# Opening two groups of weight places earlier in the load queue of a decoder layer

## The chip, the cores and the metric

The kernel runs on all 8 cores of one Trainium2 chip. Each core computes 64 of the 512 tokens; nothing is exchanged between cores, and each core reads every weight from memory for itself. The metric is device time in microseconds (us) of the slowest core. A core has TensorE (PE, matrix products; PEld is its loading of weights), VectorE (DVE), ScalarE (ACT), GpSimd (POOL) and SyncE (SP). SP computes nothing here: it issues DMAs, one after the other, in program order.

## The reference

One decoder layer with 1024 features: a half-step SwiGLU feed-forward, a mixer and a second half-step SwiGLU, each closed by a layer norm of `ALPHA * x + result`. The mixer projects the normed tokens with one matrix `w_in` and sums three gated branches:

```
q   = rms_norm(c_q)  @ mla_w_uq      # latent attention: 8 heads, 64 + 32 rotary
kv  = rms_norm(c_kv) @ mla_w_ukv     # keys (64 per head) and values (64 per head)
o_fox = causal softmax(fq, fk, fv) with a cumulative log-forget bias
o_mem = softmax(mq @ mk) @ mv        # 256 memory tokens, 4 heads of 128
merged = g0*(o_mla @ w_br_mla) + g1*(o_fox @ w_br_fox) + g2*(o_mem @ w_br_mem)
x = layer_norm(ALPHA*x + merged @ w_out);  x = layer_norm(ALPHA*x + 0.5*swiglu_ffn(x))
```

All numbers are 32-bit floats.

## The kernel before, in words

**Blocks and uses.** The host cuts all weights into blocks of 128 partitions x 1024 floats (512 KB; a few are 384 KB) and stores them in the order in which TensorE uses them. The list `FROM` holds 254 uses, numbered n = 0 to 253; `USED[name]` is the number of the first use of a step. Every finished use raises one counter, `w_used`, in that order.

**Steps.** After the first feed-forward (ending with `dn1`, uses 90 to 111) the list `STEPS` sets TensorE's order in the mixer. What matters here is the stretch `g1_1, V1, uK0 .. uK3, uV0 .. uV3, L2, g2_0, ..., fk0, ..., g2_1, ..., fk1, ..., br0, ..., fk2, fk3, fv_0, ..., fv_3, ..., br1, ..., br2`. L, T and V stand for scores, turned probabilities and values of a pair of heads; pairs 0 and 1 are those of memory, 2 to 5 of the latent branch, 6 to 9 of the forgetting branch. `g` are gate columns, `br` the branches' output matrices. Then come `out` (176 to 183), the second feed-forward `a0, b0, a1, b1, a2, b2` (184 to 231) and `dn2` (232 to 253).

**Places.** Each block is loaded into a place of 4 KB per partition. Places have a letter for their region: `s0` to `s5` are free throughout; `r` from LATE on; `e0` to `e5` lie where the latent rows (`craw`, `ckhi`, `cklo`, `kf`, `fsum`, `fneg`) stand during the mixer; `m0`, `m1` lie on the memory keys `mk` and values `mv`; `a` and `x` lie on the token rows, on `Kmla` and `Vmla`, and on the split tokens x1hi and x1lo. `raw_places(n)` says which places are open to use n, and `oldest` takes the one whose former block was used the longest ago (never used counts as oldest). Both run on the host when the program is built: place and predecessor of every block are fixed.

**The load queue.** `load(n)` on SP handles the blocks in the order of their use (lines 548 to 573). At some numbers n it waits until a region is free: `V1` finished (`pv_done` 2) and the latent rows used up (`uV3` emptied, both rotations, four small rows `f_rows` and the rotary keys `k_rope` written) at E_FREE = 170; the sixth pair's values at A_FREE = 180; the four `fv` blocks at X_FREE = 191 and every second number after (line 566). Then it waits until the former block of its place is used (line 572), and issues (line 573). All waits are in one queue: a block that must wait holds up every later one.

**Other DMAs.** POOL issues `Kmla<-kf`, 512 KB from on-chip memory to on-chip memory (the rotary part of the latent keys, copied to eight heads; semaphore `k_rope`, line 633), when the rotation of the keys is done; L2 waits for it. Behind it POOL issues two small rows of the forgetting branch (lines 636 and 637) that complete `f_rows`.

**Before a use**, blocks of `fk`, `fv` and some others are split in a high and a low part by ACT (line 659) and DVE (line 944), in the steps that `PREPARE` names; `g`, `br`, `out` and the second feed-forward use the block as it is (line 1360).

Of the kernel before, what the change touches and what calls it, by code (L numbers as in the profile page):

```python
# [117 lines left out]
FROM, USED, USES = [], {}, {}  # L118
# [30 lines left out]
def last_of(name):  # L149
    return USED[name] + USES[name] - 1  # L150
# [78 lines left out]
def layer_program(nc, xT, x, memT, positions, weights, consts, mask_in, seen_in, ones_in, gate_bias, q_norm, kv_norm,  # L229
                  forget_bias, ln1_g, ln1_b, ln2_g, ln2_b, ln3_g, ln3_b, out):  # L230
    with ExitStack() as ctx:
# [131 lines left out]

        K_FREE, V_FREE = USED["cq"] + 1, USED["cq"] + 15
        A_FIRST, K_LAST = USED["cq"] + 24, USED["g1_0"]
        E_FREE, A_FREE, X_FREE, P_FREE = USED["uK0"] + 24, USED["uK0"] + 34, USED["fv_3"] + 24, USED["a2"]

        def named(letter, count, first=0):
            return [f"{letter}{i}" for i in range(first, count)]
# [3 lines left out]
        def raw_places(n):  # L373

            if n in PAIR_OF:
                i, part = PAIR_OF[n]
                if part in "cd":
                    return [f"r{1 + i % 2}" if part == "c" else f"d{i % 2}"]
                return [f"x{4 + (part == 'b')}" if i == 0 else f"s{2 * ((i - 1) % 3) + (part == 'b')}"]
            if USED["mk0"] <= n <= USED["mv3"]:  # L380
                return named("h", 2)
            places = named("s", 6)
            if n < LATE:
                return places
            places += named("r", 4)
            if n < USED["cq"] or n >= E_FREE:
                places += named("e", 6)
            elif n < USED["ckv0"]:
                places += named("e", 6 if n < USED["mq"] else 5 if n < USED["mq"] + 4 else 4)
            if USED["cq"] <= n < USED["mq"] + 4:  # L390
                places += named("g", 1)
            if K_FREE <= n < K_LAST:
                places += named("k", 2)
            if USED["cq"] <= n < USED["fv_0"]:
                places += named("u", 1)
            if V_FREE <= n < USED["fv_0"]:
                places += named("v", 1)
            if n >= V_FREE:
                places += named("q", 2)
            if E_FREE <= n < USED["a0"]:  # L400
                places += named("m", 2)
            if n >= P_FREE:
                places += named("p", 2)
            if USED["cq"] <= n < USED["uK0"]:
                places += ["a5"]
            if A_FIRST <= n < USED["uK0"]:
                places += named("a", 5)
            if n >= A_FREE:
                places += named("a", 6)
            for j in range(4):  # L410
                if n >= X_FREE + 2 * j:
                    places += [f"x{j}", f"x{4 + j}"]
            if n >= X_FREE + 8:
                places += named("q", 4, 2)
            return places
# [21 lines left out]
        def sem(name):  # L437
            return ctx.enter_context(nc.semaphore(name))
# [27 lines left out]
        pv_done, o_ev = sem("pv_done"), sem("o_ev")  # L466
# [28 lines left out]
        def wait_emptied(eng, g):  # L495

            if g == "out":
                eng.wait_ge(n2_v, 5)
            else:
                eng.wait_ge(ev_vec if g in BY_VECTOR else ev_act, EMPTIED[g])  # L500

        def raw_of(n):
            return RAW[raw_place[n]][:, 0:WIDTH.get(n, 1024)]
# [11 lines left out]
        def first_blocks(eng, i):  # L515

            cols = slice(FIRST_PIECES[i][0] * P, FIRST_PIECES[i][1] * P)
            eng.dma_start(RAW_FIRST[:, :, cols], weights[0:FIRST, :, cols].rearrange("n p c -> p n c")
                          ).then_inc(first_in[i], 16)
# [23 lines left out]
        @blk.sync  # L543
        def _(sp):
            def load(n):
                if n == LATE:
                    sp.wait_ge(w_used, USED["dn1"])
                if n == K_FREE:
                    sp.wait_ge(hs_lo, 8)
                    sp.dma_start(lng[:], ln1_g.partition_broadcast(P)).then_inc(ln1_in, 16)  # L550
                    sp.dma_start(lnb[:], ln1_b.partition_broadcast(P)).then_inc(ln1_in, 16)
                elif n == V_FREE:
                    sp.wait_ge(w_used, last_of("dn1") + 1)
                elif n == A_FIRST:
                    sp.wait_ge(t_done, NT)
                elif n == E_FREE:

                    sp.wait_ge(pv_done, 2)
                    wait_emptied(sp, "uV3")
                    sp.wait_ge(rot, 8)  # L560
                    sp.wait_ge(f_rows, 16 * 4)
                    sp.wait_ge(k_rope, 16)
                elif n == A_FREE:
                    sp.wait_ge(pv_done, 6)
                elif n in range(X_FREE, X_FREE + 8, 2):
                    sp.wait_ge(w_used, USED["fv_0"] + (n - X_FREE) // 2 + 1)
                elif n == X_FREE + 8:
                    sp.wait_ge(w_used, last_of("fv_3") + 1)
                elif n == P_FREE:
                    sp.wait_ge(pv_done, len(PAIRS))  # L570
                if raw_before[n] >= 0:
                    sp.wait_ge(w_used, raw_before[n] + 1)
                sp.dma_start(raw_of(n), weights[FROM[n], :, 0:WIDTH.get(n, 1024)]).then_inc(w_raw[raw_place[n]], 16)

            xk = xT.rearrange("(k p) n -> p k n", p=P)
            for i, (k, k_end) in enumerate(CHUNKS):
                sp.dma_start(xstage[:, k:k_end, :], xk[:, k:k_end, :]).then_inc(x_in[i], 16)
                if i != 1:
                    first_blocks(sp, PIECE_OF[i])
            early = LOADS.index(USED[f"pa{PLAIN + 1}"])  # L580
            for n in LOADS[:early]:
                load(n)
            sp.dma_start(cst[:], consts).then_inc(c_in, 16)
            sp.dma_start(mask[:], mask_in).then_inc(k_in, 16)
            with nc.allow_non_contiguous_dma(reason="small per-feature parameters"):
                sp.dma_start(params[:, 0:KQ], q_norm.rearrange("(c p) -> p c", p=P)).then_inc(k_in, 16)
                sp.dma_start(params[:, KQ:KQ + KKV], kv_norm.rearrange("(c p) -> p c", p=P)).then_inc(k_in, 16)
                sp.dma_start(params[0:HEADS, 5:6], forget_bias.rearrange("(p a) -> p a", a=1)).then_inc(k_in, 16)
            sp.dma_start(seen[0:HEADS, :], seen_in.partition_broadcast(HEADS)).then_inc(tab_in, 16)
            late = LOADS.index(USED["dn1"] + 14)  # L590
            for n in LOADS[early:late]:
                load(n)
                if n == USED[f"pb{PLAIN + 1}"]:
                    sp.dma_start(memstage[:], memT.rearrange("(k p) n -> p k n", p=P)).then_inc(mem_in, 16)
                if n == USED[f"pb{PLAIN + 2}"]:
                    sp.wait_ge(w_used, FIRST)
                    sp.dma_start(pos[NOPE:QK_MLA, :], positions.partition_broadcast(ROPE)).then_inc(tab_in, 16)

            for t in range(NT):
                sp.dma_start(X[:, t, :], x[t * P:(t + 1) * P, :]).then_inc(xt_in[t], 16)  # L600
            for n in LOADS[late:]:
                load(n)
            sp.wait_ge(n3_v, 8)
            sp.dma_start(out[:, 0:NB], x3[LOW, :]).then_inc(y_out, 16)
            sp.wait_ge(y_out, 16 * 2)
# [1229 lines left out]
def build_program():  # L1835
    nc = bass.Bass("TRN2", target_bir_lowering=False)

    def given(name, shape, dt=F32):
        return nc.dram_tensor(name, shape, dt, kind="ExternalInput").ap()

    layer_program(
        nc, given("xT", (D, S)), given("x", (S, D)), given("memT", (D, M)), given("positions", (S,), I32),
        given("weights", (BLOCKS, P, 1024)), given("consts", (P, CONSTS)), given("mask", (P, S)),
        given("seen", (S,)), given("ones", (HEADS, S)), given("gate_bias", (3 * D,)), given("q_norm", (QL,)),
        given("kv_norm", (KVL,)),
        given("forget_bias", (HEADS,)), *[given(f"ln{i}_{p}", (D,)) for i in (1, 2, 3) for p in "gb"],
        nc.dram_tensor("out", (OWN, D), F32, kind="ExternalOutput").ap())
    return nc
# [29 lines left out]
```

## Time and profile before

| | us |
|---|---|
| time before, median of 3 runs (lowest, highest) | 623.43 (623.26, 623.79) |
| profiled execution, its own time | 617.39 |
| span of its slowest core, core 6 | 615.8 |
| spans of the other seven cores | 609.7 to 614.8 |
| PE busy on core 6 | 594.2 (96%) |
| DVE, ACT, POOL busy | 309.7, 237.5, 61.4 |
| read from HBM by core 6 | 118.96 MB, 194 GB/s over the span |

A busy share averages over stages with different limits: the first feed-forward is made of split products in which a block costs TensorE much time, the second feed-forward uses a block once for 64 tokens. The profile is that of the slowest core, 6; "core 5" below is the same execution seen on another core. Times in rows count from the first instruction of the core.

### The profile page before, as it was taken

To read this page: it belongs to the slowest core of one execution; us is meant where nothing else is said; L and a number is where in the kernel's file an instruction comes from. 1 tells how busy PE (TensorE), PEld (TensorE's weight loads), DVE (VectorE), ACT (ScalarE), POOL (GpSimd) and SP (SyncE) were. 2 spreads that over 40 slices of the span, in tenths; PEclk is the share of its full clock that TensorE was granted. 3 is DMA by queue.
4 is the path that set the end of the run, shared out by engine and by line. 5 is a ranking of instruction groups with operands and counts; after the bars stand their busy time and mean duration, and the time that the engine had idled before them with its cause. 6 is when DMAs were issued, how large, how long until landed. Compare 5 with 4: busy or idle time off the path is not lost.

```text
span 615.8 us, 10339 instructions; the slowest of 8 cores (609.7 to 615.8 us)
## 1 busy us (share of the span) xinstructions
PE 594.2 (96%) x3619; PEld 461.9 (75%) x3619; DVE 309.7 (50%) x464; ACT 237.5 (39%) x357; POOL 61.4 (10%) x45
## 2 busy tenths in 40 slices
PE   6999999999999999999999999999999999989985
PEld 5889999999999999988888877475655875433421
DVE  3778977788778988421111137725834243120001
ACT  4545545554465655553332221325535323110010
POOL 0000000000000000245444440000110000010000
PEclk8999999999999999999999999999999999989999
DMA  8773143334223243279961220999588996999993
GB/s 207 236 245 136 35 129 146 104 129 147 69 70 137 71 138 109 98 200 320 315 241 49 69 103 2 306 301 364 185 266 250 329 360 200 318 308 318 332 327 153
DMA packets 37842, 120.43 MB, mean 196 GB/s; under 512 B 4768, under 2 KB 7984, under 8 KB 37792
## 3 DMA queue, kind: packets, MB, share of 16 engines
q1 hardware_dynamic: 36768, 117.25, 58.1%
q0 software_dynamic: 944, 2.40, 1.7%
q8 instruction: 30, 0.49, 0.3%
q14 instruction: 20, 0.16, 0.1%
q10 hardware_dynamic: 80, 0.13, 0.1%
HBM read 118.96 MB, written 0.26 MB: 194 GB/s over the span
## 4 chain that ended last, share of the span: by engine, by line
PE 90%; DMA 4%; DVE 2%; issue 1%; ACT 1%; SPq 1%; POOL 0%; DVEq 0%; ACTq 0%; POOLq 0%
PE ps L1413 31%; PE ps L1469 19%; PE ps L1342 13%; PE ps L1360 13%; PE ps L1637 4%; DMA raw_p<-weights 3%; PE ps L1399 2%; PE ps L1370 2%; PE ps L1665 1%; DMA raw_first<-weights 1%; PE ps L1614 1%; PE ps L1622 1%; PE ps L1675 1%; PE ps L1706 1%; PE ps L1569 1%
## 5 line engine op out<-in xcount | busy, mean ns | idle before, releaser
L1413 PE MATMUL ps<-T_hi,whi 128*128 128x256 f32 x304 | 86.0, 283 | 0.0
L1413 PE MATMUL ps<-T_lo,whi 128*128 128x256 f32 x304 | 86.0, 283 | 0.0
L659 ACT ACTIVATE whi<-raw_s 128x1024 fp32r<-128x1024 f32 x57 | 60.2, 1058 | 33.6 <-PE ps L1413 23.2
L1413 PE MATMUL ps<-xhi,whi 128*128 128x256 f32 x228 | 64.6, 283 | 0.2 <-DVE h L1036 0.2
L1413 PE MATMUL ps<-xlo,whi 128*128 128x256 f32 x228 | 64.5, 283 | 0.0
L1413 PE MATMUL ps<-xhi,wlo_s 128*128 128x256 f32 x216 | 61.1, 283 | 0.0
L944 DVE TENSOR_TENSOR wlo_s<-raw_s,whi 128x1024 fp32r<-128x1024 f32 x46 | 56.2, 1223 | 9.0 <-ACT whi L659 7.4
L1413 PEld LDWEIGHTS ps<-T_hi,whi 128*128 128x128 f32 x304 | 58.4, 192 | 0.0
L1413 PEld LDWEIGHTS ps<-T_lo,whi 128*128 128x128 f32 x304 | 58.4, 192 | 0.0
L954 DVE TENSOR_TENSOR hlo<-h,hhi 128x512 fp32r<-128x512 f32 x22 | 16.0, 726 | 82.6 <-ACT hhi L675 82.6
L1469 PE MATMUL ps<-whi,hhi 128*128 128x512 f32 x176 | 54.6, 391 | 0.7 <-DVE wlo_s L944 0.4
L614 POOL TENSOR_TENSOR wlo_s<-raw_s,whi 128x1024 fp32r<-128x1024 f32 x11 | 26.9, 2459 | 283.2 <-ACT whi L659 283.2
L1469 PE MATMUL ps<-whi,hlo 128*128 128x512 f32 x176 | 54.2, 389 | 0.0
L1413 PEld LDWEIGHTS ps<-xhi,whi 128*128 128x128 f32 x228 | 43.7, 192 | 0.6 <-issue 0.4
L1413 PEld LDWEIGHTS ps<-xlo,whi 128*128 128x128 f32 x228 | 43.7, 192 | 0.2
L1413 PE MATMUL ps<-T_hi,wlo_r 128*128 128x256 f32 x152 | 43.0, 283 | 0.0
L1413 PEld LDWEIGHTS ps<-xhi,wlo_s 128*128 128x128 f32 x216 | 41.4, 192 | 0.0
L675 ACT ACTIVATE hhi<-h 128x512 fp32r<-128x512 f32 x22 | 13.9, 630 | 64.0 <-PE ps L1469 64.0
L1469 PEld LDWEIGHTS ps<-whi,hhi 128*128 128x128 f32 x176 | 32.7, 188 | 7.8 <-issue 1.2
L1469 PEld LDWEIGHTS ps<-whi,hlo 128*128 128x128 f32 x176 | 33.0, 188 | 6.9
L1469 PE MATMUL ps<-wlo_s,hhi 128*128 128x512 f32 x96 | 29.6, 390 | 0.0
L659 ACT ACTIVATE whi<-raw_r 128x1024 fp32r<-128x1024 f32 x25 | 26.5, 1059 | 7.6 <-PE ps L1413 6.9
(371 smaller groups left out, 1173.2 us busy)
## 6 DMA issues: line engine op xcount, KB each, us to landing
raw_s<-weights SPq DMA_DIRECT2D x78, 512.0 KB, 5.0
raw_e<-weights SPq DMA_DIRECT2D x28, 512.0 KB, 14.2
raw_r<-weights SPq DMA_DIRECT2D x24, 512.0 KB, 15.2
raw_a<-weights SPq DMA_DIRECT2D x15, 512.0 KB, 15.3
raw_x<-weights SPq DMA_DIRECT2D x13, 512.0 KB, 11.5
raw_q<-weights SPq DMA_DIRECT2D x13, 512.0 KB, 10.6
raw_h<-weights SPq DMA_DIRECT2D x8, 512.0 KB, 3.6
raw_a<-weights SPq DMA_DIRECT2D x6, 384.0 KB, 15.0
```

What stands on the lines that cost most here:

```text
L614: nc.gpsimd.tensor_tensor(parts_of(n)[1][:], RAW[raw_place[n]][:], parts_of(n)[0][:].bitcast(F32), ALU.subtract).then_inc(w_lo_pool, 1)
L659: nc.scalar.activation(parts_of(n)[0][:], RAW[raw_place[n]][:], ACT.Copy).then_inc(w_hi, 1)
L675: return nc.scalar.activation(dst, src, ACT.Copy)
L944: nc.vector.tensor_tensor(parts_of(n)[1][:], RAW[raw_place[n]][:], parts_of(n)[0][:].bitcast(F32), ALU.subtract).then_inc(w_lo_vec, 1)
L954: return nc.vector.tensor_tensor(dst, src, hi.bitcast(F32), ALU.subtract)
L1342: ins = mm(ps[:, bank, 0:width], weights_of(w, P)[:, k, :], xp[:, k, :], start=k == 0 and i == 0, stop=k == KD - 1 and i == 2)
L1360: ins = mm(ps[rows, bank, 0:width], lhs[:, k, :], raw_of(n)[:, half * width:(half + 1) * width], start=fresh and k == 0, stop=k == (chunks ...
L1370: ins = mm(ps[rows, bank, 0:width], lhs[:, 2 * i + half, :], raw_of(n)[:, half * width:(half + 1) * width], start=i == 0, stop=i == len(ns ...
L1399: ins = mm(ps[:, 6 + kb, :], mp[:, 2 * j + k, kb * P:(kb + 1) * P], weights_of(w, NB)[:, k, :], start=j == 0 and k == 0 and i == 0, stop=j ...
L1413: ins = mm(zone(bank), w_k, xp[:, k, :], start=fresh and k == 0 and i == 0, stop=k == KD // 2 - 1 and i == 2, skip_group_check=not fresh)
L1469: ins = mm(ps[:, 2 * t + half, :], hp[:, f % RING, t * P:(t + 1) * P], w[:, half * NB:(half + 1) * NB], start=start and i == 0, stop=stop ...
L1637: ins = mm(ps[:, BANK[f"fv{t}"], :], xp[:, 2 * j + kk, t * P:(t + 1) * P], weights_of(w, NB)[:, kk, :], start=j == 0 and kk == 0 and i == ...
```

## The change

Use 157 (`fk1`) becomes M_FREE = USED["uK0"] + 11, where SP waits for the values of the second memory pair, and from there on m0 and m1 are open (before: from 170). E_FREE moves from 170 to USED["uK0"] + 19 = 165, and with it the other four of its waits and the places e0 to e5.

```
+        M_FREE = USED["uK0"] + 11
-        E_FREE, ... = USED["uK0"] + 24, USED["uK0"] + 34, USED["fv_3"] + 24, USED["a2"]
+        E_FREE, ... = USED["uK0"] + 19, USED["uK0"] + 34, USED["fv_3"] + 24, USED["a2"]
...
-            if E_FREE <= n < USED["a0"]:
+            if M_FREE <= n < USED["a0"]:
                 places += named("m", 2)
...
+                elif n == M_FREE:
+                    sp.wait_ge(pv_done, 2)
                 elif n == E_FREE:
-                    sp.wait_ge(pv_done, 2)
                     wait_emptied(sp, "uV3")
                     sp.wait_ge(rot, 8)
                     sp.wait_ge(f_rows, 16 * 4)
                     sp.wait_ge(k_rope, 16)
```

Since the places are dealt out by the same rule, the places from use 157 on change. In brackets stands the use that must be over before the block can be loaded ("-": none but the wait of the region):

| uses | before | after |
|---|---|---|
| 157, 158 (fk1, br0.0) | r0 (g1_1.1), r3 (g1_1.2) | m0 (-), m1 (-) |
| 159, 160, 161 (br0.1 to .3) | r2 (g1_1.3), r1 (uK0.0), s0 (uK0.1) | r0 (g1_1.1), r3 (g1_1.2), r2 (g1_1.3) |
| 162, 163, 164 (fk2, fk3, fv_0) | s2 (g2_0.0), v0 (g2_0.1), q0 (g2_0.2) | r1 (uK0.0), s0 (uK0.1), s2 (g2_0.0) |
| 165 to 170 (fv_1 to fv_3, br1.0 to .2) | q1, s1, s4, s3, s5 (g2_0.3, fk0, g2_1.0 to .2), e0 (-) | e0 to e5 (-) |
| 171 to 175 (br1.3, br2) | e1 to e5 (-) | q0, q1, s1, s4, s3 (g2_0.2, g2_0.3, fk0, g2_1.0, g2_1.1) |
| 176 to 179 (out.0 to .3) | m0, m1 (-), r0 (fk1), r3 (br0.0) | s5 (g2_1.2), m0 (fk1), m1 (br0.0), r0 (br0.1) |
| 186 to 190 (a0.2 to .6) | r2, r1, s0, s2, q0 (br0.1, .2, .3, fk2, fv_0) | r3, r2, r1, s0, s2 (br0.2, .3, fk2, fk3, fv_0) |
| 212 (b1.4) | r0 (out.2) | s5 (out.0) |

Of all other uses the predecessor is the same as before.

## Rows read from the trace of the kernel before

**Rows 1.** Waits of PE, core 6: releaser, us in total, times, longest.
```profile
PE ps L1360 <- DMA raw_e<-weights: 1.6, 3, 0.8
PE ps L1675 <- DVE prob L1273: 0.9, 1, 0.9
...
PE ps L1360 <- DMA raw_a<-weights: 0.4, 2, 0.2
PE ps L1360 <- DMA raw_r<-weights: 0.4, 2, 0.2
PE ps L1360 <- DMA raw_p<-weights: 0.3, 2, 0.2
```

**Rows 2.** Busy time by stretches, core 6: length, PE to POOL, clock, DMA share, GB/s.
```profile
431.00:447.00 16.00, 16.00 (x86) 11.03 (x88) 13.07 (x21) 8.58 (x15) 2.63 (x5) 1.00 0.57 179
447.00:460.00 13.00, 12.11 (x71) 6.95 (x68) 5.40 (x10) 2.95 (x7) 1.11 (x3) 1.00 0.92 282
460.00:473.00 13.00, 12.86 (x82) 7.49 (x82) 7.02 (x11) 7.61 (x14) 0.00 (x0) 1.00 0.80 233
473.00:508.00 35.00, 35.00 (x180) 25.50 (x176) 11.21 (x16) 12.34 (x21) 0.00 (x0) 1.00 0.97 337
...
512.00:518.00 6.00, 6.00 (x41) 3.85 (x42) 2.65 (x5) 1.97 (x4) 0.00 (x0) 1.00 0.25 58
518.00:600.00 82.00, 76.28 (x407) 29.81 (x403) 9.58 (x22) 11.15 (x22) 2.04 (x4) 0.98 1.00 318
```

**Rows 3.** Timeline of SP, core 6: start, length, line, DMA, count.
```profile
433.31 12.92 SPq L573 DMA_DIRECT2D raw_r<-weights  x4
...
464.69 3.38 SPq L573 DMA_DIRECT2D raw_e<-weights  x6
468.12 1.73 SPq L573 DMA_DIRECT2D raw_m<-weights  x2
...
495.02 21.26 SPq L573 DMA_DIRECT2D raw_x<-weights  x8
```

**Rows 4.** Waits of SP from 425 to 520 us, core 6.
```profile
SPq L566 <- PE ps L1637: 17.1, 3, 6.2
```

**Rows 5.** Timeline of PE, core 6: start, length, line, tiles.
```profile
434.77 0.64 PE L1693 MATMUL ps<-probT,mv 128*64 128x64 f32 x16
...
446.44 1.08 PE L1665 MATMUL ps<-Kmla,Qmla 96*64 96x512 f32 x4
...
515.01 0.39 PE L1637 MATMUL ps<-whi,x1lo 128*128 128x512 f32 x1
...
607.78 1.08 PE L1360 MATMUL ps<-raw_p,hidden_turned 128*64 128x512 f32 x4 [0.16 <-DMA raw_p<-weights]
```

**Rows 6.** The tile Kmla, core 6: durations in ns, starts, time to landing.
```profile
L633 POOL DMA_DIRECT2D Kmla<-kpe_and_forget x1: 630/630/630, 439.4 to 439.4; - x1
...
DMA to landing us min/median/max: 4.7/4.7/4.7
```

**Rows 7.** The tile Kmla, core 5.
```profile
L1665 PE MATMUL ps<-Kmla,Qmla x16: 592/604/643, 444.1 to 464.0; 96*64 96x512 f32 x16
...
L633 POOL DMA_DIRECT2D Kmla<-kpe_and_forget x1: 627/627/627, 436.9 to 436.9; - x1
...
DMA to landing us min/median/max: 6.9/6.9/6.9
```

**Rows 8.** Weight loads (line 573) issued from 425 to 436 us, core 6.
```profile
L573 SPq DMA_DIRECT2D raw_r<-weights x3: 328/328/1376, 433.3 to 435.0; - x3
...
DMA to landing us min/median/max: 5.0/5.5/5.8
```

**Rows 9.** Weight loads (line 573) issued from 425 to 520 us, core 6.
```profile
DMA to landing us min/median/max: 4.1/11.3/18.6
```

**Rows 10.** Timeline of POOL, and of ACT at fk1's split, core 6.
```profile
445.50 0.51 POOL L637 DMA_DIRECT2D Qfox<-forget_sum  x1
...
463.86 1.04 ACT L659 ACTIVATE whi<-raw_r 128x1024 fp32r<-128x1024 f32 x1
```

More of the change, by code:

```diff
@@ L365, in layer_program @@
         A_FIRST, K_LAST = USED["cq"] + 24, USED["g1_0"]
-        E_FREE, A_FREE, X_FREE, P_FREE = USED["uK0"] + 24, USED["uK0"] + 34, USED["fv_3"] + 24, USED["a2"]
+        M_FREE = USED["uK0"] + 11
+        E_FREE, A_FREE, X_FREE, P_FREE = USED["uK0"] + 19, USED["uK0"] + 34, USED["fv_3"] + 24, USED["a2"]
         def named(letter, count, first=0):
```

## The prediction, made before the result was known

> **What bounds the kernel now.** I read the waits of TensorE first. Over the whole span no wait on a weight load stands in the mixer: all nine belong to line 1360's raw_e, raw_a, raw_r and raw_p, 1.6 + 0.4 + 0.4 + 0.3 = 2.7 us, and the timeline puts the last at 607.78 us, in the last blocks of `dn2` [rows 1, 5]. The longest wait that touches the changed stretch is 0.9 us at a turning of probabilities, on VectorE [rows 1]. So between the values of the second memory pair (434.77) and the end of `fv_3` (515.01 + 0.39 = 515.40) [rows 5] TensorE is the bound, and loads are hidden.
>
> Second view: the same time by stretches. The DMA engines are idle for 43% of 431 to 447 (16 x 0.43 = 6.9 us), 8% of 447 to 460 (1.0 us) and 20% of 460 to 473 (2.6 us), then nearly full to 508, nearly empty from 512 to 518 (share 0.25), and full from 518 to 600 at 318 GB/s [rows 2]. The last stretch is bound by transfers: in it TensorE only catches up with the loads, as the nine waits show.
>
> Third view: the load queue's own waits and issues. The eight x loads go out between 495.02 and 516.28, and line 566 waits 17.1 us in three pieces for the `fv` steps [rows 3, 4]. The last pair therefore leaves when `fv_3` is over, and at that moment load number 197 is at the head of the queue. Behind it lie 57 blocks: 41 of 512 KB and the 16 of a2 and b2 of 384 KB, 27.8 MB, which at 318 GB/s take 87.4 us [rows 2]. From 515.40 to the last product's end (607.78 + 1.08 = 608.86) are 93.5 us [rows 5]: these 87.4, the way of the first block, and the last block's landing and use. So the end stands at "end of fv_3 + 93.5 us", whatever was loaded before.
>
> **The change part by part.**
> *Uses 157 to 161.* Before, the first three raw_r loads left at 433.3 to 435.0 and a fourth at 433.31 + 12.92 - 0.33 = 445.90, after `uK0` was used [rows 3, 8]. Now 157 waits for the second memory pair's values, 434.77 + 0.64 = 435.41 [rows 5]. It leaves 2.1 us later than before; 158 to 161 need nothing but blocks that are over by then and follow at about 0.33 us or a little more each, two of them some 9 us earlier than before. Added on the queue: one wait that was there already, now thirteen numbers sooner. Nothing behind it is in a hurry: `fk1` is split only at 463.86 [rows 10], and even with the longest landing time of the stretch, 18.6 us [rows 9], it would be there at 435.5 + 18.6 = 454.1. Cost 0; without the cover it would be at most the 2.1 us.
>
> *Uses 165 to 170.* The six e loads left from 464.69 on [rows 3]. Their condition is complete earlier: the last of the small rows is issued at 445.50 [rows 10], the last latent value product ends before the first latent scores at 446.44 [rows 5], and in the queue they now come behind 164, which waits for the first block after those scores. They leave at about 449, some 15 us earlier. If the small rows landed late, all later loads would wait with them, but none of those is used before `fk2`, more than 20 us on. *Uses 171 to 176* follow the predecessors that held up 165 to 169 before, and leave between 450 and 466. *177 and 178* now need `fk1` and `br0.0` and leave 4 to 6 us later than the raw_m loads at 468.12 [rows 3]; *189* waits for fk3 instead of fk2, some 6 us. These are `out` and `a0` blocks, used after 530. Cost 0 for all, covered by that distance.
>
> *What the earlier loads are worth.* They fill idle DMA time, at most 6.9 + 1.0 + 2.6 = 10.5 us of it [rows 2], and the engines will be idle so much longer before 512. But no TensorE wait of that stretch was on a load, 191 to 200 wait for `fv` as before, and from 197 on only 212 has another predecessor (out.0 in place of out.2), inside a full queue. So the 57 blocks start at the same time: gain 0. What is late next is what was late before, the two last x loads.
>
> *The one transfer that the new loads can hit* is POOL's copy of the rotary keys, 512 KB over the same sixteen engines. On core 6 it leaves at 439.4 and lands 4.7 us later, at 444.1, and the scores that need it start at 446.44 [rows 5, 6]: room for a copy of 446.4 - 439.4 = 7.0 us. On core 5 it leaves at 436.9, takes 6.9 us and lands at 443.8; the scores start at 444.1, so there is hardly any room left [rows 7]. Its neighbours are the raw_r loads, which land 5.0 to 5.8 us after issue [rows 8]; three were ahead of the copy, now it is five. The trace has no copy with five loads ahead, so I bound it. Below: 4.7 us as on core 6, cost 0; a gain is excluded, as the scores can't start before the products in front of them. Above: the copy stands as a sixth block at the end of the line. The first of the five lands at 435.5 + 5.0 = 440.5, and at 524 KB / 318 GB/s = 1.65 us per block [rows 2] the sixth does at 440.5 + 5 x 1.65 = 448.8, 2.3 us too late. I take core 5's 6.9 us, the nearest row with other loads under way: 0.
>
> [...]
>
> *Sum.* Against the profiled execution's own 617.39 us (a span of 615.8 and 1.6 around it) the change is 0 + 0 + 0 = 0, so 617.4. The median of the runs shown is 623.43, 6.0 us or 1.0% above that execution; I carry the difference over unchanged: 623.4.
>
> **The rivals.**
> *A. The copy comes late (slower).* The five loads are ahead of the rotary copy; if it takes longer than 7.0 us from issue, the first latent scores wait, and since TensorE is the bound from there to `fv_3` and the loads of the tail hang on `fv_3`, each us of it reaches the end. Price 0 to 2.3 us, so 623.4 to 625.7; where it is over 1.25 us, about 625.1. For it: core 5 has 0.1 us to spare. Against it: core 6 has 2.3, and the slowest core sets the time.
>
> *B. The queue was not empty (faster).* In the profiled execution the loads before 191 are through by 512 [rows 2]. The timed runs are 6.0 us longer; if that is slower transfers, spread over the 65 us from 447 to 512 and the 93.5 us of the tail, it is 6.0 x 65 / 158 = 2.5 us more on the first part, and the tail would start behind a rest of the old loads. The change takes this rest away: at most 2.5 us, less what the first x block needs to get going anyway; I put 1.5 to 2.0, so about 621.7. For it: the engines were 0.97 busy up to 508, so a small slowdown reaches `fv_3`. Against it: nothing in the profile says where the 6.0 us lie.
>
> *C. The change doesn't do what it says.* If the small rows land late behind the five loads, the e loads move by less than 15 us. Price 0 either way: 623.4.
>
> **How the numbers follow.** A measurement of this kernel can tell about 0.2%, 1.25 us, from no change. The forecast (nothing reaches the end) gets 0.52, C 0.04; A 0.24, of which 0.21 over the bound (0.03 below it, no change that can be told); B 0.20. That makes faster 0.20, same 0.59, slower 0.21. The likeliest case by itself runs from 622.8 to 624.0. The range takes in B's 621.7 and most of A's 625.7: 621.6 to 625.3.
>
> **What would show it.** Right: raw_m loads at about 435.5 and raw_e at about 449 in the load queue's timeline; DMA shares above 0.8 in 431 to 473 and lower ones from 490 to 512; line 566 still waiting about 17 us; the scores on Kmla without a wait before them; again 93.5 us from the end of `fv_3` to the last product. Wrong for A: idle time of TensorE before line 1665 at Kmla, released by a DMA, and a copy of over 7 us. Wrong for B: fewer or shorter waits on raw_e, raw_a, raw_r and raw_p at the end, with that distance below 93.5 us. The whole argument falls if the changed kernel's TensorE reaches the end of `fv_3` at another time for a reason that is not the copy.

## The result, and the profile after

The changed kernel took 632.17 us (median of 4 runs, 629.18 to 643.36) beside 623.35 us (623.10 to 623.79) for the kernel before: a ratio of 1.0139, interval 1.0106 to 1.0172. Slower, outside the predicted range, at rival A's place and above its price. In part of the runs, of either kernel, the mean granted clock of a pair of cores or of half the chip was lower (in 8 of 19 of the kernel before on one chip 0.81 to 0.95, beside 0.976 to 0.995 on the other cores), in the traces by long stretches at 0.81, and where that hits one kernel more than the other, the ratio holds more than the change. So the reading goes by stretches of single cores.

First the waits of TensorE over the whole span on the slowest core of the profiled execution, core 5 (releaser, us in total, times, longest):

```profile
core 5 of [0, 1, 2, 3, 4, 5, 6, 7], span 633.3 us
PE ps L1666 <- DMA Kmla<-kpe_and_forget: 5.4, 1, 5.4
...
PE ps L1361 <- DMA raw_p<-weights: 0.3, 2, 0.2
...
PE ps L1361 <- DMA raw_a<-weights: 0.2, 1, 0.2
```

A line that did not exist before is now the longest: the scores on `Kmla` wait 5.4 us for the copy of the rotary keys. Of the small waits on weights in the second feed-forward, nine on core 6 of before [rows 1], three are left on this core, 0.5 us in all. Of the page, the granted clock by slices and the chain of waits (shares of the span by line):

```profile
PEclk9888888888899999999999999999979999979998
...
PE ps L1414 31%; PE ps L1470 18%; PE ps L1343 13%; PE ps L1361 11%; PE ps L1638 4%; DMA raw_p<-weights 3%; SPq L574 2%; PE ps L1400 2%; DMA Kmla<-kpe_and_forget 2%; PE ps L1666 2%; PE ps L1371 2%; DMA raw_first<-weights 1%; PE ps L1676 1%; PE ps L1707 1%; PE ps L1570 1%
```

The copy now stands in the chain itself. The digits show two things: eights in slices 2 to 11 (0.81 from 14 to 175 us), and a seven in slice 30, right behind the wait.

Core 6 is the core whose rows of before stand in this document. Its load queue (start, length, line, DMA, count) answers to [rows 3]:

```profile
core 6 of [0, 1, 2, 3, 4, 5, 6, 7], span 623.0 us
431.02 0.80 SPq L574 DMA_DIRECT2D raw_m<-weights  x2
431.91 9.89 SPq L574 DMA_DIRECT2D raw_r<-weights  x4
442.15 7.95 SPq L574 DMA_DIRECT2D raw_s<-weights  x2
450.37 4.42 SPq L574 DMA_DIRECT2D raw_e<-weights  x6
```

The tile `Kmla` on the same core (durations in ns, starts, time to landing) answers to [rows 6]:

```profile
L1666 PE MATMUL ps<-Kmla,Qmla x16: 592/643/1112, 446.0 to 467.6; 96*64 96x512 f32 x16
...
L634 POOL DMA_DIRECT2D Kmla<-kpe_and_forget x1: 627/627/627, 435.0 to 435.0; - x1
...
DMA to landing us min/median/max: 10.7/10.7/10.7
```

TensorE's timeline there (start, length, line, tiles, idle time before) answers to [rows 5]:

```profile
441.69 0.39 PE L1623 MATMUL ps<-whi,cklo 128*128 128x512 f32 x1
446.02 1.97 PE L1666 MATMUL ps<-Kmla,Qmla 96*64 96x512 f32 x4 [3.94 <-DMA Kmla<-kpe_and_forget]
...
516.13 0.39 PE L1638 MATMUL ps<-whi,x1lo 128*128 128x512 f32 x1
...
613.64 2.28 PE L1361 MATMUL ps<-raw_p,hidden_turned 128*64 128x512 f32 x8
```

Three readings. The loads went much as forecast: two raw_m 0.1 us after `V1` (which ended at 430.93), three raw_r behind them, raw_e at 450.37 instead of 464.69. The copy, issued 4.0 us behind the first of the five, took 10.7 us instead of 4.7. And the four score products took 1.97 us where they took 1.08 before: they ran at half the clock, a granted 0.50. The busy times by stretches (length, PE to POOL, granted clock, DMA share, GB/s) show it:

```profile
core 6: us, PE busy (x) PEld busy (x) DVE busy (x) ACT busy (x) POOL busy (x), PEclk, DMA share, GB/s
431.00:447.00 16.00, 12.06 (x52) 9.22 (x54) 11.74 (x20) 6.71 (x11) 3.75 (x7) 0.91 0.91 256
...
444.00:451.00 7.00, 4.98 (x12) 1.64 (x14) 1.62 (x5) 0.81 (x2) 0.00 (x0) 0.52 0.85 208
460.00:473.00 13.00, 12.86 (x87) 7.62 (x86) 6.97 (x11) 8.16 (x14) 0.00 (x0) 1.00 0.89 291
473.00:508.00 35.00, 35.00 (x183) 25.36 (x182) 10.61 (x17) 12.50 (x21) 0.00 (x0) 1.00 0.80 269
...
518.00:600.00 82.00, 77.76 (x387) 30.47 (x384) 10.59 (x23) 11.14 (x22) 2.04 (x4) 0.88 1.00 330
```

Against [rows 2]: the DMA share of 431 to 447 rose from 0.57 to 0.91, and that of 473 to 508 fell from 0.97 to 0.80: the idle time only moved to a later place. From 444 to 451 the granted clock is 0.52, and from 444.3 to 451.1 it is 0.50: half clock. And in the tail it is 0.88 here against 0.98 before.

Where the time of two cores went, each point being the end or start of an instruction in the timelines (before; after; difference, us):

| stretch | core 6 | core 5 |
|---|---|---|
| start to the end of V1 | 435.41; 430.93; -4.5 | 432.87; 448.39; +15.5 |
| V1 to the first latent scores | 11.03; 15.09; +4.1 | 11.24; 16.49; +5.3 |
| those scores to the end of fv_3 | 68.96; 70.50; +1.5 | 68.78; 69.71; +0.9 |
| fv_3 to the last product of dn2 | 93.46; 99.40; +5.9 | 93.00; 91.64; -1.4 |
| from there to the end | 6.9; 7.1; +0.1 | 7.1; 7.1; 0 |
| span | 615.8; 623.0; +7.2 | 613.0; 633.3; +20.3 |

The second and third lines are the changed stretch. Over the eight cores they add 1.6, 5.3, 4.0, 5.8, 4.4, 6.2, 5.6 and 5.9 us, a median of 5.5 (0.9%). The first and fourth lines are not: core 5 ran at 0.81 from 14 to 175 us, long before the change, and core 6 from 556 us to the end, while cores 4 and 5 of the same execution, at 0.97 and 0.94 from 557 to 617 us where core 6 has 0.81, need 90.7 and 91.6 us for the tail. So of the 8.8 us between the two medians about 5.5 lie in the changed stretch, by this trace; the rest goes with the stretches at 0.81 outside it.

### The profile page after: what moved, and what is told of

Same layout as the page of the kernel before. It is cut to its first block, busy times and chain, and to the rows that moved or that the text cites. A ratio compares the mean times of both kernels' runs of the same rounds, so it can differ in the third digit from the quotient of the medians.

```text
span 633.3 us, 10339 instructions; the slowest of 8 cores (620.3 to 633.3 us)
## 1 busy us (share of the span) xinstructions
PE 610.9 (96%) x3619; PEld 477.9 (75%) x3619; DVE 310.3 (49%) x464; ACT 237.6 (38%) x357; POOL 61.4 (10%) x45
## 3 DMA queue, kind: packets, MB, share of 16 engines
q1 hardware_dynamic: 36768, 117.25, 58.1%
## 4 chain that ended last, share of the span: by engine, by line
PE 87%; DMA 6%; SPq 2%; DVE 2%; issue 1%; ACT 1%; POOL 0%; DVEq 0%; ACTq 0%; POOLq 0%
PE ps L1414 31%; PE ps L1470 18%; PE ps L1343 13%; PE ps L1361 11%; PE ps L1638 4%; DMA raw_p<-weights 3%; SPq L574 2%; PE ps L1400 2%; DMA Kmla<-kpe_and_forget 2%; PE ps L1666 2%; PE ps L1371 2%; DMA raw_first<-weights 1%; PE ps L1676 1%; PE ps L1707 1%; PE ps L1570 1%
## 5 line engine op out<-in xcount | busy, mean ns | idle before, releaser
L1414 PE MATMUL ps<-T_hi,whi 128*128 128x256 f32 x304 | 89.2, 293 | 0.0
L1414 PE MATMUL ps<-T_lo,whi 128*128 128x256 f32 x304 | 89.2, 293 | 0.0
L1414 PE MATMUL ps<-xlo,whi 128*128 128x256 f32 x228 | 67.0, 294 | 0.0
L1414 PE MATMUL ps<-xhi,whi 128*128 128x256 f32 x228 | 67.0, 294 | 0.0
L1414 PEld LDWEIGHTS ps<-T_hi,whi 128*128 128x128 f32 x304 | 62.6, 206 | 0.0
L1414 PEld LDWEIGHTS ps<-T_lo,whi 128*128 128x128 f32 x304 | 62.6, 206 | 0.0
L1414 PEld LDWEIGHTS ps<-xhi,whi 128*128 128x128 f32 x228 | 47.0, 206 | 0.3
L1414 PEld LDWEIGHTS ps<-xlo,whi 128*128 128x128 f32 x228 | 47.0, 206 | 0.3
L1414 PEld LDWEIGHTS ps<-xhi,wlo_s 128*128 128x128 f32 x216 | 44.4, 206 | 0.0
L1414 PEld LDWEIGHTS ps<-T_hi,wlo_r 128*128 128x128 f32 x152 | 31.4, 207 | 0.0
## 6 DMA issues: line engine op xcount, KB each, us to landing
raw_e<-weights SPq DMA_DIRECT2D x28, 512.0 KB, 12.1
raw_r<-weights SPq DMA_DIRECT2D x22, 512.0 KB, 13.6
```

The lines of the kernel that those rows point to most:

```text
L1414: ins = mm(zone(bank), w_k, xp[:, k, :], start=fresh and k == 0 and i == 0, stop=k == KD // 2 - 1 and i == 2, skip_group_check=not fresh)
```

## Experiments

Theory 1: the five loads that now leave ahead of the rotary copy make it late; TensorE waits and then runs at half clock for a while. Rivals: the e loads (uses 165 to 170) do the harm by filling the DMA engines during the forgetting branch; the changed order of places harms the tail; or the whole difference is one of clock between chips and runs. Absolute times differ from chip to chip (the kernel before took 618.14 us on one, 634.12 and 654.3 us on others); each time and ratio below stands beside the kernel before on the same chip.

**Keep the change, put the copy first.** Uses 157 on also wait for the copy, and stay thirteen numbers ahead in their places.

```
                 elif n == M_FREE:
                     sp.wait_ge(pv_done, 2)
+                    sp.wait_ge(k_rope, 16)
```

> The changed kernel, whose load queue at use 157 also waits until the rotary copy has landed; the loads are otherwise as far ahead as in the changed kernel. Theory 1 (the copy is held up by the five weight loads ahead of it, TensorE stands idle before the first latent scores and then gets half its clock for some us): copy 4.7 to 5 us from issue to landing, no wait before the scores, 68.9 us from the scores to the end of fv_3, time within 0.3% of the kernel before (621.5 to 625.3). Theory 2 (the denser stream of loads itself brings the lower clock of 0.81 that six cores show from about 555 us): the stream is as dense, so the time stays over 628.

Measured: 617.92 us against 618.14, ratio 1.0001 (0.9983 to 1.0020). The tile `Kmla` of its slowest core:

```profile
core 4 of [0, 1, 2, 3, 4, 5, 6, 7], span 616.1 us
L1667 PE MATMUL ps<-Kmla,Qmla x16: 592/618/643, 446.0 to 466.1; 96*64 96x512 f32 x16
...
L635 POOL DMA_DIRECT2D Kmla<-kpe_and_forget x1: 627/627/627, 439.0 to 439.0; - x1
...
DMA to landing us min/median/max: 4.7/4.7/4.7
```

The copy is back at 4.7 to 4.8 us on all cores, the scores wait for nothing, 68.9 to 69.0 us from there to the end of `fv_3` as before, 91 to 94 us of tail. All of the loss is gone with one wait, and nothing is gained by the e loads, which still leave earlier.

**Only the memory places ahead.** E_FREE goes back to 170, M_FREE stays at 157.

```
-        E_FREE, ... = USED["uK0"] + 19, ...
+        E_FREE, ... = USED["uK0"] + 24, ...
```

> The first half of the change alone: m0 and m1 open at use 157, the latent ring still at 170. Theory 1: the same five loads stand ahead of the copy, so copy 9 to 12 us, scores 2 to 5 us late, time 627 to 634 like the changed kernel. Theory 2 (density of the whole stretch): the six ring blocks leave late as before, so the time lies nearer to the kernel before, under 627.

Measured: 636.63 us against 618.14, ratio 1.0353 (1.0317 to 1.0389). The size says little of the change: in each of its five runs at least one pair of cores had a mean clock of 0.940 to 0.945, and in the profiled one that pair, cores 0 and 1, ran at 0.81 for most of 427 to 586 us. The waits on a core that had no such stretch, 425 to 530 us, carry the verdict:

```profile
core 4 of [0, 1, 2, 3, 4, 5, 6, 7], span 614.6 us
PE ps L1666 <- DMA Kmla<-kpe_and_forget: 4.0, 1, 4.0
```

The copy took 9.8 to 11.9 us and the scores were 3 to 4.5 us late: the memory places alone bring the wait, whatever the e loads do. On the six cores outside the pair, `V1` to the end of `fv_3` is 2.4 to 6.2 us longer than before; the two smallest, 2.4 and 2.7 us, are those of cores 6 and 7, where waits of 3.0 and 3.2 us were not followed by half clock.

**Only the ring ahead.** From the kernel before, E_FREE alone; m0 and m1 open with it.

```
-        E_FREE, ... = USED["uK0"] + 24, ...
+        E_FREE, ... = USED["uK0"] + 19, ...
```

> The second half of the change alone: the latent ring opens at use 165, and with it m0 and m1; uses 157 to 164 are loaded as in the kernel before, three of them ahead of the copy. Theory 1: copy 4.7 to 7 us, no wait before the scores, 621.5 to 625.3. Theory 2: the ring's loads are as dense as in the changed kernel, so slower than before by 0.5% or more.

Measured: 617.44 us, ratio 1.0002 (0.9987 to 1.0017). Its load queue:

```profile
core 1 of [0, 1, 2, 3, 4, 5, 6, 7], span 615.2 us
432.61 12.94 SPq L573 DMA_DIRECT2D raw_r<-weights  x4
...
450.14 2.70 SPq L573 DMA_DIRECT2D raw_e<-weights  x6
452.89 1.73 SPq L573 DMA_DIRECT2D raw_m<-weights  x2
```

The e loads leave at 450.14, as early as in the changed kernel; the copy stays at 4.7 to 5.1 us, the tail at 92 to 94.7. With the copy first giving 1.0001, the rivals that blame the e loads or the tail fall.

**The wait alone.** From the kernel before, the first latent scores also wait until the block of use 160 (`br0.2`, used much later) is loaded, a load that lands a few us after they could start. No place and no load moves.

```
+                        if a == 2:
+                            wait_raw(pe, USED["br0"] + 2)
```

> The kernel before, in which the first latent scores also wait for the load of use 160, which lands some 5 us after they would start (451.4 against 446.4 on core 6); no load is moved. Theory 1: idle time of TensorE alone gives the loss: 5 us of wait, then some us at half clock (1 to 2 us more), 6 to 7 us in all, 628 to 631. Theory 2: without denser loads the cost is the wait alone or less, under 628, and the clock is not lower afterwards.

Measured: 621.19 and 621.29 us in the two of its four runs in which no core had a mean clock under 0.983; ratio 1.0076 (1.0046 to 1.0105). TensorE on core 3, timeline and busy times:

```profile
core 3 of [0, 1, 2, 3, 4, 5, 6, 7], span 615.2 us
441.59 0.39 PE L1622 MATMUL ps<-whi,cklo 128*128 128x512 f32 x1
445.77 1.98 PE L1667 MATMUL ps<-Kmla,Qmla 96*64 96x512 f32 x4 [3.79 <-DMA raw_r<-weights]
...
core 3: us, PE busy (x) PEld busy (x) DVE busy (x) ACT busy (x) POOL busy (x), PEclk, DMA share, GB/s
...
445.00:452.00 7.00, 6.23 (x16) 2.10 (x18) 2.03 (x4) 0.81 (x2) 0.00 (x0) 0.52 0.61 190
452.00:515.00 63.00, 62.86 (x336) 42.97 (x333) 22.27 (x35) 24.38 (x43) 0.00 (x0) 1.00 0.87 285
```

On the eight cores a wait of 3.1 to 3.8 us is followed by half clock (a granted 0.50), for 3.4 us on five of them and 6.8 us on three, and from the scores to the end of `fv_3` it is 69.6 to 70.9 us instead of 68.9 to 69.0. Idle and half clock together make 3.8 to 5.9 us from `V1` to the end of `fv_3`, 4.4 in the middle, and the ratio makes 0.0076 x 617 = 4.7: both parts reach the end. That is less than the 6 to 7 us expected, as the load landed 3 to 4 us late and not 5. A wait at this place, with the loads of before, is enough for a loss of the size that the changed stretch shows.

**How many loads ahead of the copy.** The wait for the copy stands at use 159, 160 or 161, so that two, three or four loads leave ahead of it.

```
+                elif n == M_FREE + 2:      # + 3, + 4 in the other two
+                    sp.wait_ge(k_rope, 16)
```

> The changed kernel with the load queue waiting for the rotary copy at use 159: two weight loads (m0, m1) ahead of the copy instead of five. If the copy stands in line behind what is queued: each load ahead adds about 1.3 us once their data overlap it, so 4.7 to 6 us for the copy, scores not late. If the engines took turns evenly between the two rings, two or five loads would make little difference: 9 us again.

> As d2, with the wait at use 160: three loads ahead, as many as in the kernel before but leaving 2 us later. Line: 6 to 7.5 us for the copy, the scores at most 1 us late. Taking turns: 9 us.

> As d2 and d3, with the wait for the rotary copy at use 161: four weight loads ahead of it. Line: between three loads (5.4 to 7.1 us on seven of eight cores, 9.6 on one) and five (8.4 to 12.1), so 7 to 10 us, scores 0 to 3 us late. Taking turns: no more than with three.

Measured, from issue to landing of the copy, over the eight cores (the times, 631.08, 634.59 and 638.9 us beside 634.12, 634.12 and 635.14 us, go with mean clocks of 0.936 to 0.983 and, for the kernel before, 0.931 to 0.979, and decide nothing):

| loads ahead | copy, us | scores late |
|---|---|---|
| 0 (copy first) | 4.7 to 4.8 | no |
| 2 | 4.7 to 5.1 | no |
| 3 | 5.4 to 7.1, one core 9.6 | on that core 2.9 us, on another 0.2 |
| 4 | 7.1 to 10.7 | on seven cores, 0.5 to 3.6 us |
| 5 (the change) | 8.9 to 12.1 | on all, 2.2 to 5.4 us |

With three ahead, core 5 shows the edge of the room in the cover:

```profile
core 5 of [0, 1, 2, 3, 4, 5, 6, 7], span 632.0 us
L1668 PE MATMUL ps<-Kmla,Qmla x16: 592/670/750, 455.2 to 475.9; 96*64 96x512 f32 x16
...
L636 POOL DMA_DIRECT2D Kmla<-kpe_and_forget x1: 627/627/627, 447.5 to 447.5; - x1
...
DMA to landing us min/median/max: 7.1/7.1/7.1
```

A copy of 7.1 us, and still no line for it among the waits. (TensorE ran at 0.81 there from 450.3 us on, a part of the room, so that is a little larger than the 7.0 us of before.) Two loads ahead cost nothing, and from the third on the copy grows with each. When they leave may count too: the three of the kernel before left some 2 us earlier, and its copy took 4.7 to 6.9 us.

**The changed kernel again,** unchanged, three times on other chips.

> The changed kernel itself, timed again beside the kernel before on one chip. Theory 1 (late rotary copy): copy 9 to 12 us, scores 2 to 5 us late, then 1 to 2 us lost at half clock; as the stall by itself cost 0.8% (e4), 0.5 to 1.2% slower, 620 to 624 where the kernel before has 617. Theory 2: 1.4% or more again, 626 and over.

> The changed kernel again, beside the kernel before, to size the loss where the runs are not disturbed. Theory 1 (late rotary copy): per core 2 to 5 us of wait before the scores and 1 to 2 us at half clock, so 0.5 to 1.0% slower than the kernel before. Theory 2 (something more than the copy): 1.4% again, with a longer way from fv_3 to the last product than before (over 95 us).

> The changed kernel once more, beside the kernel before. Theory 1 (late rotary copy, nothing else): 0.5 to 0.9% slower, as in the third timing (0.67%) and as the stall by itself (0.76%). Theory 2 (something more, as the first timing's 1.39% would have it): 1.2% or more.

Measured: 638.6 beside 634.12 us, 659.63 beside 654.3 us, and 641.2 beside 635.99 us, of which only the last gave a ratio, 1.0067 (1.0036 to 1.0097). The copy took 8.4 to 11.5 us in all three. So the kernel was slower each time, and the one ratio is nearer to the 0.9% of the trace and the 0.76% of the wait alone than to 1.39%.

**Fill the wait, so that the clock stays up.** Eight products that nobody uses stand ahead of the latent scores.

```
+                        if a == 2:
+                            for _ in range(8):
+                                mm(ps[:, 5, 0:256], ident, cst[:, 0:256], start=True, stop=True)
```

> The changed kernel with eight products of no use (identity times constants, 256 columns each, into a bank that is free) ahead of the first latent scores: TensorE works in most of the time in which it would wait for the copy. Theory 1 in two parts: the copy is as late as in the changed kernel (9 to 12 us), so the scores start as late; but the stretch at half clock behind it goes, and 1 to 2 us come back: 0.1 to 0.3% below the changed kernel. If the half clock costs nothing by itself: same as the changed kernel.

Measured: 660.88 us beside 659.63 us for the changed kernel on the same chip, not the 0.1 to 0.3% less that was expected. On cores 0 to 3, whose mean clocks in the two profiled executions were 0.957 to 0.964 beside 0.889 to 0.903 on the others, the medians of the spans are 627.2, 627.5, 626.7 and 627.5 us with the products and 627.7, 625.3, 625.5 and 626.8 without. Core 0, the waits from 425 to 530 us and the tile `Kmla`:

```profile
core 0 of [0, 1, 2, 3, 4, 5, 6, 7], span 627.5 us
PE ps L1604 <- DVE rk_diagonals L1192: 0.8, 1, 0.8
...
L1669 PE MATMUL ps<-Kmla,Qmla x16: 592/618/643, 457.9 to 477.3; 96*64 96x512 f32 x16
...
L634 POOL DMA_DIRECT2D Kmla<-kpe_and_forget x1: 627/627/627, 446.7 to 446.7; - x1
...
DMA to landing us min/median/max: 8.8/8.8/8.8
```

Without the products cores 0 and 3 had 3.4 us of half clock here; with them no core of the four has any (the score products take 592 to 643 ns again), and the wait is gone too, but the copy landed at 446.7 + 8.8 = 455.5 and the scores start at 457.9: the filling work itself took longer than the wait it replaced. So here the half clock went with the idle stretch. From `V1` to the end of `fv_3` cores 0 and 3, which had had it, took 0.8 to 1.0 us less with the products, and cores 1 and 2, which had not, 1.8 us more each: filling it this way gives nothing back over the cores. A shorter filling was not tried.

**Use the room earlier.** If earlier loads gain nothing because `fv` holds the queue, opening more of the queue there could. From the kernel before: E_FREE at `uK0` + 16, and `fv_2` and `fv_3` in v0 and u0, two places that are closed to other blocks earlier, so that two more blocks go out before `fv_3` ends (X_FREE is 193).

```
-        E_FREE, A_FREE, X_FREE, ... = USED["uK0"] + 24, USED["uK0"] + 34, USED["fv_3"] + 24, ...
+        E_FREE, A_FREE, X_FREE, ... = USED["uK0"] + 16, USED["uK0"] + 34, USED["fv_3"] + 26, ...
...
+            if n == USED["fv_2"]:
+                return ["v0"]
+            if n == USED["fv_3"]:
+                return ["u0"]
...
-            if USED["cq"] <= n < USED["fv_0"]:
+            if USED["cq"] <= n < USED["uK0"] + 4:
                 places += named("u", 1)
-            if V_FREE <= n < USED["fv_0"]:
+            if V_FREE <= n < USED["uK0"] + 9:
                 places += named("v", 1)
```

> The kernel before with the latent ring and m0, m1 open from use 162 (nothing more ahead of the copy than before), and with fv_2 and fv_3 put into v0 and u0, which nobody writes until these two are used; two more blocks are then loaded before fv_3 ends, and the tail after it holds 55 blocks instead of 57 (X_FREE 193). If the tail is bound by the transfers queued when fv_3 ends: 2 x 1.6 = 3.2 us less from the end of fv_3 to the last product, time 0.4 to 0.6% below the kernel before. If the tail is bound by something else: no change within 0.2%.

> The kernel with fv_2 and fv_3 in v0 and u0 again. If the tail is bound by the 57 blocks queued when fv_3 ends, 55 give 2 x 1.6 = 3.2 us less from there to the last product (about 90 us where the kernel before has 91 to 95), and 0.3 to 0.6% less time; else no change within 0.2%.

> The kernel with fv_2 and fv_3 in v0 and u0, to be timed where TensorE has its full clock in the tail. If transfers bound the tail there: 89 to 91 us from the end of fv_3 to the last product where the kernel before has 91 to 95, time 0.3 to 0.6% below it. If the clock is at 0.81 in parts of the tail, TensorE is the bound and nothing changes within 0.2%, as in the two runs so far.

Measured: 633.17 beside 634.12 us, 635.96 beside 635.99 (0.9985, 0.9962 to 1.0009) and 635.57 beside 635.14 (1.0006, 0.9983 to 1.0029): no gain that can be told. The waits of the second run from 500 us on:

```profile
core 0 of [0, 1, 2, 3, 4, 5, 6, 7], span 631.3 us
PE ps L1735 <- DVE moments L1295: 2.5, 2, 1.2
PE ps L1744 <- DVE x L1305: 1.9, 1, 1.9
...
```

No wait for a load is left there, and the last load lands 5 to 10 us before the last product (1.2 us in the kernel before). TensorE was at 0.81 for part of that tail (0.86 in the mean of 560 to 600 us, 0.89 from there to 625), and it, not the loads, set the end. Whether the two blocks are worth something at full clock stays open.

## Why the prediction was wrong

*Raw_m and raw_e loads: right in the main.* The raw_m loads left 0.1 us behind `V1`, no wait for another load appeared in the mixer, and `fk1` was there in time. The raw_e loads left 19.4 us behind `V1` on core 6 (450.37 - 430.93); before it was 29.3 (464.69 - 435.41), and the forecast makes 13.6 (449 - 435.41). They stand behind use 164, which waits for a block used after the late scores.

*What the earlier loads are worth: right.* Zero. The copy put first (1.0001) and the ring alone (1.0002) are the change without its collision, and both leave the time where it was, with the tail hanging on `fv_3` as the first part of the prediction had it. Of rival B a sign can be seen: on cores 4 and 5, which had 0.98 and 0.96 from 518 to 600 us, the way from `fv_3` to the last product fell from 94.1 and 93.0 to 90.7 and 91.6 us, and the waits on loads at its end from 2.4 us each to 1.1 and 0.5. But the eight cores of the kernel before span 90.9 to 94.9 us, and those of the copy put first 91.0 to 94.1, so it proves nothing. B was not put to its own test: on the chip of these two the kernel before took 618.14, near the profiled 617.39, and where it took 634 to 636 its mean clocks were 0.926 to 0.979 instead of the profiled 0.987 to 0.994, so that these times say nothing of the transfers.

*"The one transfer that the new loads can hit": this step failed.* The place and the neighbours were right, and the room of 7.0 us nearly so: from the landing to the first score product 0.35 us pass (445.67 to 446.02 on core 6), which leaves 6.65. The term in the sum was mis-sized. I took core 5's 6.9 us as the nearest row, and so 0. Even that row does not quite give 0: on core 5 of the kernel before, the scores start 11.24 us behind `V1`, on the other seven cores 11.03 to 11.05, so this copy was already 0.2 us late. And in that row three loads were ahead, while the question was five: 8.9 to 12.1 us in the changed kernel. The upper bound, the copy as the sixth block, was the nearer picture, but its price of 9.4 us from issue was too low for seven of the eight cores. It lets the blocks go by at 1.65 us each, the rate of a full queue at 318 GB/s; on core 6 the first landed at 434.16 and the fifth at 444.19, (444.19 - 434.16) / 4 = 2.5 us each.

Nor was it quite a place in a line. The copy landed 1.5 us behind the fifth load on core 6 and 0.3 us behind it on core 5, but 1.0 to 1.2 us ahead of it on cores 1, 2 and 7. The packets of the DMA queues (kind: packets, MB, share of the time of the 16 engines) show where its time went; q1 is SP's queue, with 117.25 MB over the whole span, and q0 POOL's, with 2.40. The 4.3 us behind the copy's issue on core 6, in the changed kernel:

```profile
core 6 of [0, 1, 2, 3, 4, 5, 6, 7], span 623.0 us
...
q1 hardware_dynamic: 353, 1.30, 97.5%
```

and in the kernel before:

```profile
core 6 of [0, 1, 2, 3, 4, 5, 6, 7], span 615.8 us
...
q0 software_dynamic: 139, 0.52, 67.2%
q1 hardware_dynamic: 6, 0.02, 1.2%
```

In the changed kernel not one packet of the copy ran in that time; in the kernel before nearly all of it did. On the eight cores its first packet began 4.4 to 5.3 us after issue (1.2 us before), and from there it shared the engines with what was left of the loads. What held the first packet so long is not shown.

The expectations of the runs with two and more loads ahead had a rival to the line: engines that take turns evenly between the two rings, so that two or five loads make little difference. The measurement decides against pricing the copy by it: for 4.4 to 5.3 us the copy got no turn, and the time from issue grew from 4.7 us with no load ahead to 7.1 to 10.7 us with four.

*What was left out altogether: the clock.* The prices of rival A, 0 to 2.3 us, were idle time alone. The idle stretch was followed by 3.4 or 6.8 us at half clock (a granted 0.50) on seven of the eight cores, which added 0.8 to 2.3 us; on core 0, where the wait was 2.2 us, it was not there. The same place shows both: the granted clock is 0.52 from 445 to 452 us behind the wait made by hand, and 1.00 in the 13 us behind the same scores of the kernel before [rows 2].

*That core 6 "has 2.3 to spare, and the slowest core sets the time".* An argument against A that was no argument: all eight cores run the same queue order, and with five loads ahead all eight were late.

The parts together: 2.2 to 5.4 us of lateness, up to 2.3 us of half clock, a median of 5.5 us over the cores, 0.9%. The wait alone gave 0.76%, the one ratio of the repeats 0.67%. What the first timing has beyond that (1.39%) coincides with the stretches at 0.81 that the trace shows outside the changed part. That they explain all of it is argued, not shown, and whether the change brings more of them was not tested.

## What to carry to other kernels

A load moved ahead in one queue is priced by what it now stands in front of in the others: list every transfer issued within the next 10 us, its room, and the number of blocks that will be ahead of it, and price it as last in the line or worse unless a run shows better (here the sixth block's place made 9.4 us, and the copy took 8.9 to 12.1). Idle time of TensorE can have a second part, a stretch at half clock behind it: where it came, a wait of 3 to 4 us cost 4 to 6 here, and where it did not, a wait of 3.0 to 3.2 us cost 2.4 to 2.7. And loads that leave earlier are worth nothing where a later point in the queue waits for the same engine as before; look for that point first.

## What the runs showed of the hardware

The 512 KB copy between on-chip memories (`Kmla<-kpe_and_forget`, issued by POOL) in the profiled execution of each run, eight cores each; ahead of it stand 512 KB loads on SP's queue, which left within the 4 us before it:

| loads ahead | run | issue to landing, us | median | issue to first packet, us |
|---|---|---|---|---|
| 0 | copy first (e1_copy_first) | 4.7 to 4.8 | 4.7 | 1.2 |
| 2 | d2_ahead | 4.7 to 5.1 | 4.8 | 1.2 |
| 3 | d3_ahead | 5.4 to 7.1, one 9.6 | 6.9 | 1.3 to 3.1 |
| 4 | d4_ahead | 7.1 to 10.7 | 8.9 | 2.5 to 4.7 |
| 5 | the changed kernel | 8.9 to 12.1 | 10.3 | 4.4 to 5.3 |

In the kernel before the three ahead left some 2 us earlier, and the copy took 4.7 to 6.9 us. When the changed kernel was run again it took 8.4 to 11.5. So in these runs two loads ahead cost nothing, and each further one 1.4 to 2.1 us; part of it is the time to the copy's first packet.

Behind waits of 3.1 to 5.4 us at one place TensorE's granted clock fell to 0.50 for 3.4 or 6.8 us, on each core that waited so long in the profiled executions of the changed kernel (seven cores) and of the one with the wait alone (all eight); behind a wait of 2.2 us on core 0 of the changed kernel it stayed at 1.00. The length of the wait does not set it, neither for how long (in the changed kernel 3.1 us on core 1 had 6.8 us behind it, 3.2 us on core 2 had 3.4) nor whether: with the memory places alone 3.0 and 3.2 us on cores 6 and 7 had none behind them, and when the changed kernel was run again, 1.7 us on core 0 (641.2 us) had 3.4.

The granted clock of 0.81 came to pairs of cores: in the profiled execution of the changed kernel cores 4 and 5 had it from 14 to 175 us, for 161 us, while their neighbours on the same die, 6 and 7, had 1.00. From 555 to 557 us on, until 617 to 623 us, the other six cores had it, and 4 and 5 did not (0.97 and 0.94 in the mean of 557 to 617 us). So it was not the whole die at one time.
